# Transposes of the last hidden units inside the down projection, and four banks for the last products of a dense feed-forward

## The diff under test

The four transposes of the last 256 hidden units (`hid_transposes(LAST, 2)`) are issued between the two halves of the down projection of the block before, no longer behind both. Their high and low parts are written to `xhi` and `xlo` (free by then) in place of `hidhi` and `hidlo`. ACT writes the high part before the split of tile `T_LAST + 5`, no longer behind it; DVE the low part before the same split. The last four groups of products go to banks 0, 1, 2 and 3 and no longer wait for additions. DVE takes one more wait ahead of the first of the last additions, for its own earlier ones.

```diff
--- before.py
+++ after.py
@@ -656,9 +656,9 @@
                     last = nc.scalar.activation(act_g[:, t, 0:width], ps[:, t, 0:width], ACT.Silu, scale=scale_of(FFN0, t))
                 last.then_inc(f_act, 1)
 
-            def hid_hi(j, k=4):
+            def hid_hi(j, k=4, dst=hidhi):
                 act.wait_ge(f_t, j + 1)
-                nc.scalar.activation(hidhi[:, 0:k, :], ps[:, 4:6, :].rearrange("p b (k s) -> p (b k) s", k=2)[:, 0:k, :],
+                nc.scalar.activation(dst[:, 0:k, :], ps[:, 4:6, :].rearrange("p b (k s) -> p (b k) s", k=2)[:, 0:k, :],
                                      ACT.Copy).then_inc(f_hhi, 1)
 
             act.wait_ge(s_used, T_FFN + 2)
@@ -686,8 +686,9 @@
             act.wait_ge(f_h, LAST)
             silu(LAST, 256)
             hid_hi(LAST - 1)
+            upto(T_LAST + 4)
+            hid_hi(LAST, 2, xhi)
             upto(T_LAST + 5)
-            hid_hi(LAST, 2)
             upto(T_LAST + 6)
             left_hi(3)
             act.wait_ge(s_zero, 16 * (MAX_PASS - N_EXP + 1))
@@ -1186,14 +1187,14 @@
                                                     ALU.mult, ALU.mult)
                 last.then_inc(f_h, 1)
 
-            def hid_lo(j, k=4):
+            def hid_lo(j, k=4, hi=hidhi, lo=hidlo):
                 dve.wait_ge(f_hhi, j + 1)
-                dve.tensor_tensor(hidlo[:, 0:k, :], ps[:, 4:6, :].rearrange("p b (k s) -> p (b k) s", k=2)[:, 0:k, :],
-                                  hidhi[:, 0:k, :].bitcast(F), ALU.subtract).then_inc(f_ht, 1)
-
-            def add_down(t, half):
+                dve.tensor_tensor(lo[:, 0:k, :], ps[:, 4:6, :].rearrange("p b (k s) -> p (b k) s", k=2)[:, 0:k, :],
+                                  hi[:, 0:k, :].bitcast(F), ALU.subtract).then_inc(f_ht, 1)
+
+            def add_down(t, half, b=6):
                 part = h[:, t, half * CH:(half + 1) * CH]
-                dve.tensor_tensor(part, part, ps[:, 6 + t, :], ALU.add).then_inc(f_add, 1)
+                dve.tensor_tensor(part, part, ps[:, b + t, :], ALU.add).then_inc(f_add, 1)
 
             dve.wait_ge(s_used, T_FFN + 4)
             dve.wait_ge(s_rstd, RSTD[FFN0])
@@ -1234,14 +1235,17 @@
                 add_down(0, half)
                 dve.wait_ge(s_used, T_LAST + 3 + half)
                 add_down(1, half)
-            hid_lo(LAST, 2)
+                if half == 0:
+                    hid_lo(LAST, 2, xhi, xlo)
             upto(T_LAST + 6)
             for i in range(4):
                 if i < 3:
                     dve.wait_ge(f_d, 2 * LAST + 1 + i)
                 else:
                     dve.wait_ge(s_used, T_LAST + 5)
-                add_down(i % 2, i // 2)
+                if i == 0:
+                    dve.wait_ge(f_add, 4 * LAST)
+                add_down(i % 2, i // 2, 2 * (i // 2))
             left_lo(3)
             upto(T_IN1 + 2)
             rstd_of(MIX1)
@@ -1841,15 +1845,15 @@
                         last = three(ps[:, 6 + t, :], [x[:, k, t * P:(t + 1) * P] for x in (hidhi, hidlo)],
                                      [x[:, k, :] for x in w], k == 0, k == 3)
                     last.then_inc(f_d if t == 0 else s_used, 1)
-            hid_transposes(LAST, 2)
+                if half == 0:
+                    hid_transposes(LAST, 2)
             pe.wait_ge(f_ht, LAST + 1)
             pe.wait_ge(s_lo, T_LAST + 5)
             w = tile(T_LAST + 4, 2, D)
             for i in range(4):
                 half, t = i // 2, i % 2
-                pe.wait_ge(f_add, 4 * LAST + i - 1)
                 for k in range(2):
-                    last = three(ps[:, 6 + t, :], [x[:, k, t * P:(t + 1) * P] for x in (hidhi, hidlo)],
+                    last = three(ps[:, 2 * half + t, :], [x[:, k, t * P:(t + 1) * P] for x in (xhi, xlo)],
                                  [x[:, k, half * CH:(half + 1) * CH] for x in w], k == 0, k == 1)
                 last.then_inc(f_d if i < 3 else s_used, 1)
 
```

## The program it belongs to

```python
D_MODEL, SEQ, DEPTH, FF_DENSE = 1024, 256, 2, 2816

def swiglu(x, w_gu, w_down):
    gate, up = jnp.split(x @ w_gu, 2, axis=-1)
    return (jax.nn.silu(gate) * up) @ w_down

    for layer in range(DEPTH):
        hn = rms_norm(h, mix_norm_g[layer])
        if layer % 2 == 0:
            ...
            h = h + mix @ w_out_even[i]
            h = h + swiglu(rms_norm(h, ffn_norm_g[layer]), w_gu_dense[i], w_down_dense[i])
        else:
            qkv = hn @ w_in_odd[i]
            ...
```

## Baseline

| | |
|---|---|
| median of 3 runs | 1467.08 us (1463.59 to 1468.41) |
| profiled execution | 1466.93 us, its span 1465.2 us |
| mean granted clock of PE | 0.992 |
| PE busy | 1419.6 us (97%) |
| DVE busy | 1155.9 us (79%) |
| ACT busy | 942.4 us (64%) |
| chain that ended last | PE 84%, issue 8%, DVE 4%, ACT 1%, DMA 1%, POOL 1% |
| idle before the first of the expert products (L1593, `whi,xghi`, 896 of them) | 4.7 us |
| DMA queue of the weights | 419.33 MB, 76.7% of the span |

### One profiled run, no edit

One profiled execution on the slowest core, in us unless ns is written; L12 is line 12 of the kernel. 1 busy time (PEld: TensorE's weight loads), 2 busy tenths in 40 slices (PEclk: granted clock), 3 DMA queues, 4 the chain that ended last, 5 costly groups with the idle time before them and its releaser, 6 DMA issues.

```text
span 1465.2 us, 18479 instructions
## 1 busy us (share of the span) xinstructions
PE 1419.6 (97%) x6669; PEld 1167.9 (80%) x6669; DVE 1155.9 (79%) x1036; ACT 942.4 (64%) x818; POOL 76.9 (5%) x100
## 2 busy tenths in 40 slices
PE   7999999999988999999999999999999999999996
PEld 6867888887776877888888888888888888888874
DVE  5565555567776698888888988889888888898896
ACT  5655434334464567777777777777777777777773
POOL 0300000000043100000000000000000000001000
PEclk9999999999989999999999999999999999999999
DMA  9603665554416579999999999999999999999992
GB/s 335 228 1 115 231 199 189 184 181 154 157 55 235 180 268 358 369 382 383 375 365 409 359 355 420 370 364 391 377 363 388 377 378 369 401 360 398 418 354 89
DMA packets 126717, 435.39 MB, mean 297 GB/s; under 512 B 9008, under 2 KB 13520, under 8 KB 112336
## 3 DMA queue, kind: packets, MB, share of 16 engines
q1 hardware_dynamic: 119216, 419.33, 76.7%
q0 software_dynamic: 3200, 11.54, 2.0%
q10 hardware_dynamic: 4256, 3.92, 0.8%
HBM read 426.89 MB, written 7.87 MB: 297 GB/s over the span
## 4 chain that ended last, share of the span: by engine, by line
PE 84%; issue 8%; DVE 4%; ACT 1%; DMA 1%; POOL 1%; DVEq 0%; POOLq 0%; SPq 0%; ACTq 0%
PE ps L1593 76%; PE ps L1607 2%; PE ps L2029 1%; DVE wlo L996 1%; DVE wlo L1494 1%; PE ps L1769 1%; DMA raw<-w_in_even 1%; PE ps L1623 1%; ACT whi L502 0%; DMA outputs<-y_f 0%; PE ps L1736 0%; POOL share L974 0%; PE ps L1761 0%; PE ps L2036 0%; PE ps L1798 0%
## 5 line engine op out<-in xcount | busy, mean ns | idle before, releaser
L1494 DVE TENSOR_TENSOR wlo<-raw,whi 128x2048 fp32r<-128x2048 f32 x330 | 750.8, 2290 | 108.7 <-ACT whi L781 107.7
L781 ACT ACTIVATE whi<-raw 128x2048 fp32r<-128x2048 f32 x330 | 630.5, 1918 | 205.1 <-PE ps L1593 203.6
L1593 PE MATMUL ps<-whi,xghi 128*128 128x512 f32 x896 | 354.4, 396 | 4.7 <-DVE wlo L1494 4.2
L1593 PE MATMUL ps<-whi,xglo 128*128 128x512 f32 x896 | 349.4, 390 | 0.0
L1593 PE MATMUL ps<-wlo,xghi 128*128 128x512 f32 x896 | 349.1, 390 | 0.0
L1593 PEld LDWEIGHTS ps<-whi,xghi 128*128 128x128 f32 x896 | 168.3, 188 | 45.7 <-DVE wlo L1494 11.6
L1593 PEld LDWEIGHTS ps<-whi,xglo 128*128 128x128 f32 x896 | 168.2, 188 | 35.8
L1593 PEld LDWEIGHTS ps<-wlo,xghi 128*128 128x128 f32 x896 | 168.4, 188 | 33.2
L1593 PE MATMUL ps<-whi,hehi 128*128 128x512 f32 x448 | 175.9, 393 | 1.7 <-DVE wlo L1494 1.6
L1593 PE MATMUL ps<-whi,helo 128*128 128x512 f32 x448 | 174.5, 389 | 0.0
L1593 PE MATMUL ps<-wlo,hehi 128*128 128x512 f32 x448 | 174.3, 389 | 0.0
(11 more groups left out here) (294 smaller groups left out, 1188.9 us busy)
## 6 DMA issues: line engine op xcount, KB each, us to landing
raw<-w_gu_moe SPq DMA_DIRECT2D x221, 1024.0 KB, 7.3
raw<-w_down_moe SPq DMA_DIRECT2D x112, 1024.0 KB, 7.2
raw<-w_gu_dense SPq DMA_DIRECT2D x22, 1024.0 KB, 5.1
raw<-w_in_odd SPq DMA_DIRECT2D x12, 1024.0 KB, 5.1
raw<-w_down_dense SPq DMA_DIRECT2D x11, 1024.0 KB, 5.0
raw<-w_in_even SPq DMA_DIRECT2D x6, 1024.0 KB, 14.6
raw<-w_out_even SPq DMA_DIRECT2D x4, 1024.0 KB, 9.0
raw<-w_out_odd SPq DMA_DIRECT2D x4, 1024.0 KB, 5.8
```

Of the source, the lines that this page charges most:

```text
L781: nc.scalar.activation(whi[n % SPLIT][:, :], src[:, :], ACT.Copy).then_inc(s_hi, 1)
L1494: dve.tensor_tensor(wlo[n % SPLIT][:, :], src[:, :], whi[n % SPLIT][:, :].bitcast(F), ALU.subtract).then_inc(s_lo, 1)
L1593: last = pe.matmul(out, left[l], right[r], start=start and i == 0, stop=stop and i == 2)
```

## Expected

The matrix engine (PE) was taken as the bound, standing still between short dependent steps. The next stage would start at about 331.2 us instead of 333.93, gaining 2.7 us: 1467.1 - 2.7 = 1464.4 us, range 1461.0 to 1467.3.

## On the chip

About level: a run takes 0.25% less time than it did.

| | before | after |
|---|---|---|
| median of 12 runs each | 1466.86 us | 1463.78 us |
| lowest to highest | 1462.1 to 1470.33 us | 1458.99 to 1465.98 us |
| profiled execution | 1466.93 us, span 1465.2 us | 1463.8 us, span 1462.1 us |
| PE busy | 1419.6 us | 1419.7 us |
| DVE busy | 1155.9 us | 1155.4 us |

The ratio of the times is 0.9975, with a 95% interval of 0.9965 to 0.9984. Of 1466.86 us that is 3.7 us less, between 2.3 and 5.1. The medians differ by 3.1 us, and so do the spans of the two profiles. The busy time of every engine is the same within 0.5 us; what went is waiting.

A forecast was written before the change was run, and what follows sets the result against it.

The forecast's parts named there:

- Where the bound lies: From down projection's end to the next stage, 12.16 us: PE is the bound but waits between dependent steps, some 4.5 us idle.
- The 24 last products run without a wait: After the down projection, ending at about 322.2 us, the 24 products run without a wait to about 327.7 us.
- VectorE is then last: Additions follow a weight split ending at about 326.5 us instead of 326.96; four of 0.65 us each end at about 329.2.
- Transposes from 327.8 us, next stage from 331.2 us: Two additions free the transposes; 0.5, 0.9 and 1.7 us for transposes, high and low parts; next stage 331.2, not 333.93.
- The price: The preceding weight split comes 0.8 us later, where its weights are already ahead.
- The strongest way to slower: Two copies ahead of the weight splits (0.6 and 0.7 us) hold in-order engines back, delaying additions as much: 1468.4 us.
- The gain lasts to the end: In the experts PE has nearly no idle time (4.7 us before 896 products), DMA close behind; the 2.7 us should last.

## Afterwards

### Why the prediction was right

The prediction was 1464.4 us with a range of 1461.0 to 1467.3, a gain of 2.7 us that would be worth 0.2%; 1463.78 us was measured, 0.25% less than before (0.16 to 0.35%).

The main cause of the measured gain: at the end of the dense feed-forward the matrix engine had stood still for 1.4 us until the low part of the last hidden units was ready, and for 1.0 us until an addition had freed a bank, and with the change both waits are gone: the transposes of these units come inside the down projection before them, and the last four groups of products have a bank each. The change took 2.61 us (18.82 to 16.21) out of the stretch, which here means the time from VectorE's first addition for the last full block's down projection to the first product of the next stage. The rest of the measured difference is within the interval of the ratio: among runs of the same mean clock (0.992) the medians of the kernels differ by 2.66 us.

Point by point, with the times of the kernel after moved by 0.32 us, the offset of the two profiles at the same addition ahead of the change:

- Where the bound lies. The prediction put some 4.5 us of idle PE time between the end of the down projection and the next stage, and said that it is made of waits in line, not of work. The waits are right and the size is too high: the trace before has 3.8 us there (1.4 for the low part, 1.0 for an addition, 1.4 for the next left operand). The 4.5 us is not a term of the forecast time. The busy times of PE before and after (1419.6 and 1419.7 us) show that no work went.
- The 24 last products run without a wait, to about 327.7 us. The last one ended at 327.69 us (326.98 + 0.39 + 0.32), from this line of the kernel after:

```profile
326.98 0.39 PE L1597 MATMUL ps<-whi,xlo 128*128 128x512 f32 x1
```

- VectorE is then last. The split would end at about 326.5 us, the four additions at 329.2. The trace has 326.58 and 328.97 us: the additions took 2.47 us together, 0.62 each, where 0.65 was taken. An experiment bears on this step: with the additions put ahead of the split the stretch fell by another 0.37 us and PE went into the transposes without a gap.
- Transposes from 327.8 us, next stage from 331.2 us. Measured 327.83 and 331.32 us. That the second number came so near is in part luck: the terms named for it, 0.5, 0.9 and 1.7 us, add up to 330.9 us, and the prediction gives no source for the other 0.3. The trace has 0.67, 0.85 and 1.67 us and three pieces of "issue" between them, 0.29 us in all. The first four transposes took 0.67 us in the chain where they had taken 0.45, as PE waited inside them for the additions (0.9 us in two waits of its weight loads, in part behind running work). The next stage began 0.1 us later than forecast, which is why the gain of the stretch (2.61 us) stayed below the 2.73 us between 333.93 and the forecast 331.2.
- The price: the weight split before it 0.8 us later, where its weights are ahead. VectorE's half started 0.86 us later (318.91 + 0.32 against 318.37), and no wait for it shows in the trace.
- The strongest way to slower, copies that hold ScalarE and VectorE back until the additions come later, did not happen. ScalarE's copy pushed its next split back by 0.87 us (316.97 + 0.32 against 316.42), into time in which ScalarE had been idle. VectorE's copy ran 0.69 us from 317.11, in a gap before its next split.
- The gain lasts to the end. In the experts PE has 4.6 us of idle time before 896 products after the change and had 4.7 before it, and the last products of the kernel started 3.1 us earlier, 0.3 of which the profile had ahead of the change.

What the prediction did not separate is how the two parts share the gain, and they are not additive. The early transposes alone gained 0.37 us in the stretch: the products started earlier, and then PE waited 2.0 us for an addition that stood behind a weight split, where it had waited 1.0 us before. That is from the profile in which the clock stayed whole; in another one of the same kernel a fall of the clock behind the wait made the stretch 1.6 us longer. The four banks alone gained 1.32 us: the products still started late. Together they gained 2.61 us, 0.9 more than the sum.

VectorE's fixed order is the key to this: in the changed kernel the first group of products was done at about 323.3 us and its addition started at 326.18, behind the split. The Trainium skill states this in "PSUM — Partial Sum Buffer", section "Engine vs sequencer instructions": the queues of ScalarE and VectorE are strictly first in, first out. The trace agrees: with the split moved behind, the same addition started at 323.15 us.

In the trace with the additions put first they run at 323.15, 324.51, 325.87 and 327.23 us; the first three read one bank while PE's products run on in others, in one piece. The Trainium skill, on the same page in "Summary: rules for kernel authors", tells kernel authors to read PSUM from another bank than the one that a running matmul writes. With four banks for four groups that holds here without any wait of PE for an addition.

What stays open: the ratio of all runs has its middle at 3.7 us, 1.1 us more than the stretch. The runs before had a mean clock of 0.990 or 0.991 in 9 of 27 executions, those after the change in 2 of 12. With the early transposes alone it was 2 of 11, with the four banks alone 0 of 11, and with the additions ahead of the split 1 of 11. Whether that is chance or whether the clock falls less often with these changes is not shown.

### What to carry to other kernels

Where a chain of small dependent steps ends a stage, lay out each engine's program order beside the times at which its inputs are ready: here an early start of PE was worth only what VectorE, which works in order, let through. Early inputs without free banks gained 0.37 us, free banks without early inputs 1.32, and both together 2.61. When the gain is a few microseconds, compare the distance between two marks inside the traces, and runs of the same granted clock; the whole times scatter by more than the gain.

### What the runs showed of the hardware

The granted clock of PE goes with nearly all the scatter between runs. Of 27 executions of the kernel before, the 11 with a mean clock of 0.992 lie within 1.2 us (1466.2 to 1467.4 us), those at 0.990 have a median of 1469.46 us and the one at 0.996 took 1462.1 us. Most of what is missing from a full clock lies in the second layer ahead of the experts: in the profile before, the granted clock (in these lines the third number from the end) was 0.95 from 334 to 500 us and 1.00 from 500 to 1440 us.

```profile
334.00:500.00 166.00, 153.48 (x791) 124.03 (x792) 116.50 (x227) 79.91 (x168) 33.36 (x40) 0.95 0.41 142
```

The same stage can keep its clock in another run. From 420 to 430 us the kernel before had 0.66, and a second profile of the kernel with the early transposes alone (1461.67 us, mean clock 0.996) had 1.00:

```profile
420.00:430.00 10.00, 9.92 (x57) 8.45 (x58) 8.21 (x27) 6.21 (x28) 5.66 (x9) 0.66 0.01 2
```

```profile
420.00:430.00 10.00, 8.04 (x53) 6.22 (x53) 9.51 (x30) 6.61 (x33) 5.96 (x10) 1.00 0.01 2
```

And the same pause of PE, 2.0 us in two profiles of that kernel, was followed by such a fall in one of them (granted clock 0.57 from 328 to 332 us, 12 products in 4.39 us) and by none in the other (1.00, 3.06 us). A single profile can thus show a stretch 1.6 us too long, and only the second profile told that apart from the kernel's own doing.
